# Delta-rule stage of a hybrid encoder layer: work moved between VectorE, GpSimd, ScalarE and DMA, and matmuls moved within a step

## What was changed

- The transposed keys and values of a tile (`pre`, step 0) lie in PSUM. Before, ScalarE copied them to KVtm, and GpSimd made Ks, Vb and Kd of it in steps 2 to 4. Now VectorE makes the three out of PSUM in step 0; KVtm is gone, and Ks has three buffers.
- `level` on TensorE is cut in two. The squarings stay at the start of a step; the products with XY, Pm and the transposes (`level_end`) come at its end, behind `pre`, `chain`, projection and convolution. On VectorE `level` comes behind `pre` and `chain`.
- In `chain`, the products V and S and what follows them come one step later (2 and 4 in place of 1 and 3, Sbf in step 5 in place of 4).
- The row scale of x was spread over the partitions by an fp32 matmul of ones with a diagonal matrix, and copied out of b7 by ScalarE. Now SyncE stores the 512 scales to DRAM and loads them back, broadcast to 128 partitions. It is made one slot earlier, and the stage has one slot more at its start.
- `u_part` works in eight parts of 512 elements in place of four of 1024.
- The initial value of XY takes its lower half out of PSUM in place of the copy B0t, without the wait between.

```diff
+    r_d = nc.dram_tensor("r_row", [1, 512], F32).ap()
...
-            KVtm = SB(s1, "KVtm", [128, 8, 128], BF16)
-            Ks = [SB(s1, f"Ks{i}", [128, 4, 128], BF16) for i in range(2)]
+            Ks = [SB(s1, f"Ks{i}", [128, 4, 128], BF16) for i in range(3)]
...
-            SLOTS = range(-6, T + 8)
+            SLOTS = range(-7, T + 8)
...
-                if t_ % 4 == 2 and 0 <= t_ // 4 + 1 < NSB:
-                    B7["rb", t_ // 4 + 1] = len(B7)
-                if TPRE <= t_ - 7 < T:
-                    B7["pq", t_ - 7] = len(B7)
...
+            UP = ((1, 5), (1, 6), (2, 4), (2, 5), (2, 6), (3, 4), (3, 5), (3, 6))
...
+                def level_end(n, st):
+                    A0, B0 = A0t[n % 2], B0t[n % 2]
+                    X = XY[n % 2]
                     if 1 <= st <= 5:
...
-                        e.wait_ge(s_ks, n + 1)
-                        heads(ps[3], lambda h: Ks[n % 2][:, h, :], lambda h: Yt[n % 2][:, h, :]).then_inc(s_pW, 1)
-                    elif st == 1:
+                        e.wait_ge(s_b7, B7["kv", n] + 1)
+                        heads(ps[3], lambda h: Ks[n % 3][:, h, :], lambda h: Yt[n % 2][:, h, :]).then_inc(s_pW, 1)
+                    elif st == 2:
...
-                    elif st == 3:
+                    elif st == 4:
                         e.wait_ge(s_Vn, n + 1)
                         heads(b5, lambda h: Kd[n % 3][:, h, :], lambda h: Vn[:, h, :]).then_inc(s_pS, 1)
...
-                def row_scale(s):
-                    b7_free(("rb", s))
-                    e.wait_ge(s_dg, s + 1)
-                    e.matmul(b7[:, 0:512], lhsT=ones_f[:], rhs=flat(diag[:]), start=True, stop=True).then_inc(s_prb, 1)
...
+                        if 0 <= tau - 6 < T:
+                            level_end(tau - 6, st)
...
-                        e.wait_ge(s_pkv, n + 1)
-                        if n:
-                            e.wait_ge(s_ks, n)
-                        e.activation(out=KVtm[:].rearrange("p h c -> p (h c)"), in_=b7[:].bitcast(BF16), func=AF.Copy).then_inc(s_b7, 1)
...
-                    if st == 4:
+                    if st == 5:
...
-                def row_scale(s):
-                    e.wait_ge(s_prb, s + 1)
-                    if s:
-                        e.wait_ge(s_u, 4 * s)
-                    e.activation(out=rbc[:], in_=b7[:, 0:512], func=AF.Copy).then_inc(s_b7, 1)
...
-                        if st == 5 and 0 <= tau + 6 < 4 * NSB:
-                            square_x(tau + 6)
+                        if st == 5 and 0 <= tau + 7 < 4 * NSB:
+                            square_x(tau + 7)
...
-                    if st == 1:
+                    if st == 0:
+                        s, t, tsl = tile_of(n)
+                        S_ = sc[s % 2]
+                        e.wait_ge(s_pkv, n + 1)
+                        e.wait_ge(s_sc, s + 1)
+                        if n >= 3:
+                            e.wait_ge(s_pS, n - 2)
+                        K4 = b7[:].bitcast(BF16)[:, 0:512].rearrange("p (h c) -> p h c", h=4)
+                        V4 = b7[:].bitcast(BF16)[:, 512:1024].rearrange("p (h c) -> p h c", h=4)
+                        e.tensor_tensor(out=Ks[n % 3][:], in0=K4, in1=col4(S_[:, 0, 4 * t:4 * t + 4]), op=ALU.mult)
+                        e.tensor_tensor(out=Vb[n % 3][:], in0=V4, in1=col4(S_[:, 2, 4 * t:4 * t + 4]), op=ALU.mult)
+                        e.tensor_tensor(out=Kd[n % 3][:], in0=K4, in1=col4(S_[:, 1, 4 * t:4 * t + 4]), op=ALU.mult).then_inc(s_b7, 1)
+                    elif st == 1:
...
                         e.wait_ge(s_pT, n + 1)
-                        e.tensor_copy(out=flat(B0t[n % 2][:]), in_=b6[:].bitcast(BF16)[:, 0:512]).then_inc(s_B0, 1)
-                        e.tensor_tensor(out=XY[n % 2][LO, :, :], in0=A0t[n % 2][LO, :, LO], in1=ident_b4(LO), op=ALU.add)
-                        e.wait_ge(s_B0, n + 1)
-                        e.tensor_tensor(out=XY[n % 2][HI, :, :], in0=B0t[n % 2][HI, :, HI], in1=ident_b4(HI), op=ALU.add).then_inc(s_XY0, 1)
+                        bt = b6[:].bitcast(BF16)[:, 0:512]
+                        e.tensor_copy(out=flat(B0t[n % 2][:]), in_=bt)
+                        e.tensor_tensor(out=XY[n % 2][HI, :, :], in0=bt.rearrange("p (h c) -> p h c", h=4)[HI, :, HI], in1=ident_b4(HI), op=ALU.add).then_inc(s_B0, 1)
+                        e.tensor_tensor(out=XY[n % 2][LO, :, :], in0=A0t[n % 2][LO, :, LO], in1=ident_b4(LO), op=ALU.add).then_inc(s_XY0, 1)
...
-                    if st == 1:
+                    if st == 2:
                         e.wait_ge(s_pV, n + 1)
                         e.tensor_copy(out=flat(Vn[:]), in_=b5[:, 0:512]).then_inc(s_Vn, 1)
-                    elif st == 3:
+                    elif st == 4:
...
                 def u_part(s, i):
-                    v = 4 * s + i
+                    v = 4 * s + i // 2
                     e.wait_ge(s_xq[v % 2], 16 * (v // 2 + 1))
-                    e.wait_ge(s_b7, B7["rb", s] + 1)
+                    if i == 0:
+                        e.wait_ge(s_rbl, 16 * (s + 1))
                     if s >= 2 and i == 0:
                         e.wait_ge(s_pco, s - 1)
                         e.wait_ge(s_pj, first_item(s - 1))
                         if s - 2 >= SPRE - 1:
                             e.wait_ge(s_us[s % 2], 16 * ((s - 2 - SPRE + 1) // 2 + 1))
-                    e.tensor_tensor(out=uT[s % 2][:, 2 * i:2 * i + 2, :], in0=xTq[v % 2][:], in1=rbc[:].unsqueeze(1).to_broadcast([128, 2, 512]),
-                                    op=ALU.mult).then_inc(s_u, 1)
+                    e.tensor_tensor(out=uT[s % 2][:, i, :], in0=xTq[v % 2][:, i % 2, :], in1=rbc[:], op=ALU.mult).then_inc(s_u, 1)
...
-                        if 0 <= tau - 6 < T:
-                            level(tau - 6, st)
...
+                        if 0 <= tau - 6 < T:
+                            level(tau - 6, st)
                         if a in SILU:
                             silu(SILU[a])
-                        if 0 <= tau // 4 + 1 < NSB and (tau % 4, st) in ((2, 3), (2, 6), (3, 1), (3, 5)):
-                            u_part(tau // 4 + 1, ((2, 3), (2, 6), (3, 1), (3, 5)).index((tau % 4, st)))
+                        if 0 <= tau // 4 + 1 < NSB and (tau % 4, st) in UP:
+                            u_part(tau // 4 + 1, UP.index((tau % 4, st)))
...
-                def pre(n, st):
-                    s, t, tsl = tile_of(n)
-                    S_ = sc[s % 2]
-                    if st == 2:
-                        e.wait_ge(s_b7, B7["kv", n] + 1)
-                        e.wait_ge(s_sc, s + 1)
-                        if n >= 2:
-                            e.wait_ge(s_pW, n - 1)
-                        if n >= 3:
-                            e.wait_ge(s_pS, n - 2)
-                        e.tensor_tensor(out=Ks[n % 2][:], in0=KVtm[:, 0:4, :], in1=col4(S_[:, 0, 4 * t:4 * t + 4]), op=ALU.mult)
-                    elif st == 3:
-                        e.tensor_tensor(out=Vb[n % 3][:], in0=KVtm[:, 4:8, :], in1=col4(S_[:, 2, 4 * t:4 * t + 4]), op=ALU.mult)
-                    elif st == 4:
-                        e.tensor_tensor(out=Kd[n % 3][:], in0=KVtm[:, 0:4, :], in1=col4(S_[:, 1, 4 * t:4 * t + 4]), op=ALU.mult).then_inc(s_ks, 1)
...
                     e.tensor_tensor(out=xr[:], in0=xms[:], in1=mhalf[:, 0:4], op=ALU.pow).then_inc(s_xr, 1)
-                    e.wait_ge(s_xr, s + 1)
-                    e.tensor_tensor(out=diag[:], in0=ident4(), in1=col4(xr[:]), op=ALU.mult).then_inc(s_dg, 1)
...
-                        if st == 7 and tau % 4 == 1 and 0 <= tau // 4 + 1 < NSB:
+                        if st == 7 and tau % 4 == 0 and 0 <= tau // 4 + 1 < NSB:
...
+                            c_ = UP.index((tau % 4, st))
+                            v = 4 * (tau // 4 + 1) + c_ // 2
+                            if c_ % 2 and v + 2 < 4 * NSB:
+                                e.wait_ge(s_u, 2 * v + 2)
                                 load_part(v + 2)
+                        if (tau % 4, st) == (1, 0) and 0 <= tau // 4 + 1 < NSB:
+                            s = tau // 4 + 1
+                            e.wait_ge(s_xr, s + 1)
+                            if s:
+                                e.wait_ge(s_rbl, 16 * s)
+                            e.dma_start(out=r_d.rearrange("o (t p) -> p (o t)", p=128), in_=xr[:], allow_slow_non_contiguous=True).then_inc(s_rst, 16)
+                        if (tau % 4, st) == (1, 2) and 0 <= tau // 4 + 1 < NSB:
+                            s = tau // 4 + 1
+                            e.wait_ge(s_rst, 16 * (s + 1))
+                            if s:
+                                e.wait_ge(s_u, 8 * s)
+                            e.dma_start(out=rbc[:], in_=r_d.to_broadcast([128, 512])).then_inc(s_rbl, 16)
```

More of the change, by code:

```diff
@@ L223, in build_program @@
             xr = SB(s1, "xrs", [128, 4])
-            diag = SB(s1, "diag", [128, 4, 128])
             rbc = SB(s1, "rbc", [128, 512])
@@ L270, in build_program @@
```

(38 more changed lines are left out.)

## The computation

```python
u = rms_norm(h, mix_norm_gain)                    # the row scale of x
proj = u @ w_in
aq, ak, av, dqkv, dgate, da, db = jnp.split(proj, SPLITS, axis=-1)
o_att = rms_norm(chunked_rel_attention(aq, ak, av, ...), att_out_gain)
dq, dk, dv = jnp.split(causal_short_conv(dqkv, dn_conv_w), 3, axis=-1)   # conv(4) + SiLU
# gated delta rule, by chunks of 64:
k_beta, v_beta = k * beta[..., None], v * beta[..., None]
a_strict = where(strict, einsum('id,jd->ij', k_beta, k) * l_mask, 0.0)
t_mat = a_strict + eye(CHUNK)
value = triangular_solve(t_mat, v_beta)
k_cumdecay = triangular_solve(t_mat, k_beta * exp(decay)[..., None])
def step(S, inp):                                 # one chunk
    v_new = val - einsum('cd,de->ce', kc, S)
    o = einsum('cd,de->ce', qd, S) + einsum('ij,je->ie', att, v_new)
    S = S * cd + einsum('cd,ce->de', kt, v_new)
o_dn = rms_norm(o) * silu(dgate)
h = h + concat([o_att, o_dn]) @ w_out
h = h + square(relu(rms_norm(h) @ w_ff1)) @ w_ff2
```

## Baseline

| | |
|---|---|
| median of 3 runs | 2243.54 us (2241.41 to 2291.05) |
| profiled execution, its time | 2243.69 us |
| span of its slowest core | 2241.8 us |
| spans of its 8 cores | 2226.4 to 2241.8 us |
| granted TensorE clock, mean of a core | 0.905 to 0.913 |
| TensorE busy | 1774.4 us (79%) |
| VectorE busy | 827.1 us (37%) |
| ScalarE busy | 1031.0 us (46%) |
| GpSimd busy | 877.7 us (39%) |
| in 110 to 1260 us: TensorE, VectorE, ScalarE, GpSimd busy | 978.37, 623.88, 677.98, 486.67 us |
| granted clock in 110 to 860, 860 to 1160, 1160 to 1260 us | 0.89, 0.97, 0.80 |

### One profiled run, no edit

One profiled execution on the slowest core, in us unless ns is written; L12 is line 12 of the kernel. 1 busy time (PEld: TensorE's weight loads), 2 busy tenths in 40 slices (PEclk: granted clock), 3 DMA queues, 4 the chain that ended last, 5 costly groups with the idle time before them and its releaser, 6 DMA issues. The chain is left out here.

```text
span 2241.8 us, 53485 instructions; the slowest of 8 cores (2226.4 to 2241.8 us)
## 1 busy us (share of the span) xinstructions
PE 1774.4 (79%) x19060; PEld 1027.2 (46%) x19060; DVE 827.1 (37%) x1600; ACT 1031.0 (46%) x2104; POOL 877.7 (39%) x1217
## 2 busy tenths in 40 slices
PE   0388888888888888898886647778865689899898
PEld 0144544444544454454444423433434555566663
DVE  1155565565455654555555622332321100000000
ACT  2256655566655566556654434554433321223320
POOL 7134343344334444344345873332342422233330
PEclk9998898898888999999997659999987899999999
DMA  6331122211122122211101342333353211101111
GB/s 203 117 114 58 59 68 67 77 58 58 59 67 68 58 86 68 77 58 49 58 2 39 105 132 97 123 102 132 127 175 141 104 57 57 57 15 53 48 38 57
DMA packets 56527, 178.63 MB, mean 80 GB/s; under 512 B 5200, under 2 KB 6352, under 8 KB 53968
## 3 DMA queue, kind: packets, MB, share of 16 engines
q1 hardware_dynamic: 56272, 175.22, 23.7%
HBM read 153.18 MB, written 22.02 MB: 78 GB/s over the span
## 5 line engine op out<-in xcount | busy, mean ns | idle before, releaser
L566 PE MATMUL ps<-uT,WinD 128*128 128x512 bf16 x1152 | 356.0, 411 | 33.5 <-DVE uT L798 14.4
L1626 POOL TENSOR_TENSOR aT<-rz 128x256 bf16<-128x256 f32 x256 | 156.8, 616 | 345.3 <-ACT rz L1579 344.0
L739 DVE TENSOR_TENSOR XY<-ps,XY 128x256 bf16<-128x256 f32 x320 | 134.7, 421 | 339.0 <-PE ps L416 338.6
L612 ACT ACTIVATE ABt<-ps 128x512 bf16<-128x512 f32 (+1 forms) x320 | 177.1, 554 | 106.4 <-PE ps L400 88.3
L1523 PE MATMUL ps<-nT,W1a 128*128 128x256 bf16 x1536 | 183.9, 285 | 39.5 <-ACT rz L1579 28.3
L975 POOL COPY prw<-prw 128x3 bf16<-128x3 bf16 x144 | 38.4, 267 | 397.5 <-PE ps L576 397.2
L1523 PEld LDWEIGHTS ps<-nT,W1a 128*128 128x128 bf16 x1536 | 156.0, 102 | 66.7 <-issue 42.6
L1614 DVE TENSOR_TENSOR hr<-ps,hr 128x512 f32<-128x512 f32 x32 | 22.1, 691 | 434.4 <-PE ps L1536 434.4
L701 ACT ACTIVATE prw<-ps 128x512 bf16<-128x512 f32 x144 | 86.4, 600 | 195.0 <-PE ps L566 194.9
L576 PE MATMUL ps<-prw,dgw 128*128 128x512 bf16 x576 | 160.6, 404 | 5.6 <-ACT prw L701 2.0
L415 PE MATMUL ps<-XY,ABt 64*64 64x64 bf16 x1280 | 97.4, 199 | 82.3 <-DVE XY L739 78.1
(11 more groups left out here) (263 smaller groups left out, 4290.1 us busy)
## 6 DMA issues: line engine op xcount, KB each, us to landing
xtok<-xs SPq DMA_DIRECT2D x64, 512.0 KB, 3.5
xTq<-xsT SPq DMA_DIRECT2D x64, 512.0 KB, 4.1
stgA<-w_ff SPq DMA_DIRECT2D x47, 512.0 KB, 4.2
hr<-w_ff SPq DMA_DIRECT2D x17, 512.0 KB, 4.6
stgD<-w_in SPq DMA_DIRECT2D x8, 1028.0 KB, 6.0
xres<-xs SPq DMA_DIRECT2D x16, 512.0 KB, 5.2
out<-xres SPq DMA_DIRECT2D x16, 512.0 KB, 4.7
hn<-out SPq DMA_DIRECT2D x16, 512.0 KB, 5.0
```

The lines of the kernel that those rows point to most:

```text
L566: m = e.matmul(bank[:, 0:512], lhsT=Wc(kt, c0, c0 + 128), rhs=U[:, kt, :], start=(kt == 0), stop=(kt == 7))
L612: e.activation(out=ABt[l % 2][:].rearrange("p a h c -> p (a h c)")[:, 0:w], in_=ps[2][:, 0:w], func=AF.Copy).then_inc(s_AB, 1)
L739: e.tensor_tensor(out=flat(X[:]), in0=ps[4][:, 0:256], in1=flat(X[:]), op=ALU.add).then_inc(s_XY, 1)
L1626: e.tensor_tensor(out=aT[ob % 2][:, ft, :], in0=rz[z % 2][:], in1=rz[z % 2][:], op=ALU.mult).then_inc(s_aT, 1)
```

## A guess before measuring

In the delta-rule stage in-order TensorE was taken to lose time waiting for XY and Pm and at half clock behind such gaps. Terms -60 - 18 - 35 + 20 = -93 us took 2243.5 to 2150 us, range 2095 to 2215.

## Measured

The edit cost 6.2% of the run time.

The changed kernel takes 2384.15 us (median of 4 runs, 2380.04 to 2480.97) against 2242.76 us: the ratio is 1.0615, with a 95% interval of 1.0565 to 1.0664. It is slower, by about 141 us; 2150 us was forecast.

A forecast was written before the change was run, and what follows sets the result against it.

The forecast's parts named there:

- 5 us for the scale's way through DRAM at the start: Row scale of x stored to DRAM and loaded back: charged 5 us, at the start of the stage.
- The rival that was named: Delta-rule stage: VectorE, with 133 us more, becomes what every step waits for, clock unchanged, 2255 us; no chance of its own.
- The waits for XY and Pm: TensorE in the delta-rule stage: 60 us of the 87.2 us of waits for XY and Pm were to go.
- The clock: TensorE in the delta-rule stage: with fewer gaps less work runs at half clock, estimated at 35 us more saved.
- The charges: Delta-rule stage: 10 us for waits made by VectorE's new work, 5 us for projections' waits in the last sixteen tiles.
- The fp32 matmul: Row-scale matmul on TensorE falls away: 9.6 us in 600 us, 18 us saved over the delta-rule stage.
- The sign: Whole kernel: faster by over 2% at 0.79, within 2% at 0.16, slower by over 2% at 0.05.

## Afterwards

### Why the prediction was wrong

**The main cause.** The row scale's store to DRAM, 512 pieces of 4 bytes once in four tiles on each of 8 cores. With the row scale made by the fp32 matmul again and everything else of the change kept, the kernel takes 2141.8 us; with the store cut into 128 pieces of 16 bytes and nothing else altered it takes 2136.4 us (the scales then come back in a permuted order, so that this kernel measures the work and is no correct one); the changed kernel takes 2384.15 us, the kernel before 2242.76 us. Put alone into the kernel before, the way through DRAM costs 131 us, and the mere store, for whose data nobody waits, 77 us (by the time of one run each).

**The step that failed** is the charge of "5 us for the scale's way through DRAM at the start". It took the way for a short delay that is seen once and is hidden behind a slot afterwards. The rows that were read had no store of small pieces to price it by. Measured, the way costs 242 us (2384.15 against 2141.8 us). The load can be issued only 15 to 21 us after the store in eleven of the 16 blocks (9 us in the other five). VectorE, which takes its work in order, stands before the first part of uT for 166.8 us in all, 54.3 us of them before the very first one, where it had stood 34.4 us with the matmul. And while the store is under way engines stop that have no part in it, VectorE for up to 12.8 us at once on the core shown. The store alone, put into the kernel with the matmul scale, takes 120 of the 242 us. At the start, where slots are short, the way costs 51 us (first state update at 217.1 in place of 165.8 us); with 16-byte pieces 9 us.

The Trainium skill, page "DMA: Bandwidth & Descriptors", section "Anatomy of one DMA — SWDGE (gpsimd) path", says that a transfer's semaphore moves only when the last byte is confirmed in its target, and that this "can cause a surprisingly long delay especially when the write target is HBM". The trace agrees in so far as the delay stands behind the packets: of a store issued at 615.98 us they are through by 617.3 us, and SyncE goes on at 634.75 us. Whether the confirmation was late or only the signal of it, no run tells; signals that have nothing to do with the store were late in the same stretch. The page tells this of transfers issued by GpSimd and speaks of some 2 us; the traces of this case differ and decide: 3.0 us of waiting for 128 pieces of 16 bytes, mostly 15 to 21 us from the store to the load for 512 pieces of 4 bytes.

**The rival that was named**, that VectorE with 133 us more work becomes what every step waits for, is not what happened. Its three scalings measured 692, 680 and 680 ns, as forecast, and the kernel that has them and makes the scale by matmul is 101 us faster than before. In that kernel only two terms of the forecast are missing, the way through DRAM and the fp32 matmul that falls away, so the others can be read from it.

**The waits for XY and Pm** were to lose 60 of 87.2 us. In that kernel 57.1 us of them are left (24.4 + 20.4 + 12.3, in a stretch of the same work), so 30 went: half of the term. They did become short, at most 1.6 us where the longest had been 3.0.

**The clock** was put at 35 us, an estimate without a working, and this was half of what came. For the same number of matmuls, 13117 and 13097, TensorE is busy 69 us less, at a granted clock of 0.97 in place of 0.90; a 128x512 matmul of the projections takes 382 ns in place of 411. The forecast read this from a 2 us stretch with TensorE at work for 0.20 us and a later one at 0.50; between them stands one at 1.00, so these rows gave the kind and no size. That it was the shorter gaps that raised the clock is the likely reading; no run changes the gaps alone.

**The charges** for waits by VectorE's new work and in the last tiles, 15 us, do not show: 69 us of busy time and 31 us of idle time make up the whole gain. Without the fp32 matmul and the way through DRAM the forecast's terms come to -80 us (-60 - 35 + 15), and -101 us was measured.

**The fp32 matmul** was put at 18 us. The kernel without it and with the cheap store is 5 us faster than the one with it, which is within the spread of their runs (2133.9 to 2148.5 us, and 2139.9 and 2143.7 us). By the starts of the state update, in one execution of each, it loses 9 us at its start and gains 9 us behind it. So the matmul was worth some 9 us by these two traces, an estimate, and the cheapest way through DRAM that was tried gave all of it back.

So the forecast -93 us was near to what the rest of the change is worth (-105 us with the cheap store, 2136.4 against 2241.15 us). In part that is luck: the term for the waits was twice too large and that for the clock half of what came, and the two errors nearly cancel. The sign was turned round by the one term that had no row behind it, and the range, up to 2215 us, left no room for it.

### What to carry to other kernels

A transfer's price is not its bytes: count its pieces. Here 512 pieces of 4 bytes cost some 242 us over 16 stores and 128 pieces of 16 bytes about as little as the matmul that they replace. But storing numbers as the partitions hold them changes their order, and a load that puts it right was not tried; of the correct kernels the one that kept the matmul is the fastest. A change that is made of several parts should be read slot by slot: here most slots had become shorter, and the few long ones told at once which part to undo. A term for which no row of the trace gives a price belongs into the range, not as 5 us into the sum.

### What the runs showed of the hardware

- A store of 512 pieces of 4 bytes to DRAM held up signals between engines that have no part in it. Its packets took 0.4 us on the DMA engines; after them TensorE's finished transposes reached VectorE 14 us late, with no DMA traffic and no engine at work for 10 us. With 128 pieces of 16 bytes, or without a store, no wait on a core with complete records ended in this way; two of the eight cores in each of these traces lack 264 or 265 matmul records, and in the delta-rule stage they show at most two such waits, of 1.3 us or less. On which path the signals and the small writes meet, no run here tells; nor whether it is the size of the pieces, their number, or that pieces of neighbouring partitions lie 4 bytes apart, since all three were changed at once.
- A core can be stopped without a store of its own: in the kernel before with the store added, a core stopped for 3.9 us and went on nine microseconds ahead of its own store, while, by their own clocks, its three neighbours' stores were under way. That the stores of the eight cores fall into the same few microseconds may thus be a part of the price. One core storing alone was not tried.
- Every execution here is also recorded by the profiler, so that a part of the recording in these stops can't be excluded: the small packets and the signals are recorded too. The times are those of recorded executions throughout.
- A broadcast load of one 2 KB row to 128 partitions landed in 3.6 us (median) and cost nothing (2237.26 against 2242.76 us, one run); right behind the store of 4-byte pieces of the same row it took 6.9 us, behind that of 16-byte pieces 5.7 us. Why a just-written row is slower was not tried.
- The Trainium skill, page "DMA: Bandwidth & Descriptors", section "Specifications", says that transfers below 512 bytes are done by reading, changing and writing back. No run here can show that. Pieces of 4 and of 16 bytes are both below that size, and only the first were dear, so this rule alone would not have given the price.
